# VectorE's order in an expert block: gated product and low part of x ahead of the split of the next w1

**Trace summary.** How to read it: one execution, slowest core, us unless ns; L and a number is a source line. 1 busy time by engine, 2 the same in 40 slices (tenths; PEclk the granted TensorE clock), 3 DMA queues, 4 the chain that set the end, 5 groups by cost and what they waited for, 6 DMA issues and landing times. The chain is left out here.

```text
span 1692.5 us, 20764 instructions
## 1 busy us (share of the span) xinstructions
PE 1405.1 (83%) x6658; PEld 985.6 (58%) x6659; DVE 1082.2 (64%) x1228; ACT 687.1 (41%) x759; POOL 128.6 (8%) x112
## 2 busy tenths in 40 slices
PE   3888989369927999999997299799994599999980
PEld 2454555234425888888885244388642488878770
DVE  2189999954377885686541802376435688888834
ACT  3201101041116774686441500166311577777732
POOL 0000000000001111111010200000000111112201
PEclk9999999679958999999998599899996699999995
DMA  9357455211028997797771800130100899999954
GB/s 333 109 199 266 150 208 211 112 49 53 38 92 326 390 399 266 279 399 292 260 285 69 304 21 0 40 60 2 38 25 26 313 386 398 399 398 397 400 208 186
DMA packets 155693, 354.91 MB, mean 210 GB/s; under 512 B 7697, under 2 KB 24833, under 8 KB 155649
## 3 DMA queue, kind: packets, MB, share of 16 engines
q1 hardware_dynamic: 139120, 298.68, 48.3%
q0 software_dynamic: 8784, 31.99, 5.0%
q10 hardware_dynamic: 7744, 23.68, 3.5%
HBM read 318.57 MB, written 35.75 MB: 209 GB/s over the span
## 5 line engine op out<-in xcount | busy, mean ns | idle before, releaser
L1349 DVE TENSOR_TENSOR W_LO<-WRAW,W_HI 128x2048 fp32r<-128x2048 f32 x192 | 433.6, 2288 | 131.0 <-ACT W_HI L1273 130.8
L1273 ACT ACTIVATE W_HI<-WRAW 128x2048 fp32r<-128x2048 f32 x192 | 362.6, 1913 | 146.5 <-DMA WRAW<-in_moe_w 50.3
L1210 PE MATMUL PS<-W_HI,XLO 128*128 128x512 f32 x624 | 251.7, 403 | 17.3 <-DVE XLO L1358 17.3
L1212 PE MATMUL PS<-W_HI,XHI 128*128 128x512 f32 x624 | 246.4, 395 | 0.0
L1211 PE MATMUL PS<-W_LO,XHI 128*128 128x512 f32 x624 | 245.8, 394 | 0.0
L975 PE MATMUL PS<-HT,RING 128*128 128x512 f32 (+1 forms) x512 | 173.3, 495 | 6.8 <-DVEq L1046 6.8
L975 PEld LDWEIGHTS PS<-HT,RING 128*128 128x128 f32 x512 | 96.7, 193 | 86.2 <-issue 72.7
L1210 PEld LDWEIGHTS PS<-W_HI,XLO 128*128 128x128 f32 x624 | 119.0, 191 | 46.4 <-issue 17.4
L1210 PE MATMUL PS<-W_HI,HLO 128*128 128x512 f32 x312 | 127.0, 407 | 9.8 <-DVE HLO L1370 9.8
L1212 PEld LDWEIGHTS PS<-W_HI,XHI 128*128 128x128 f32 x624 | 118.8, 190 | 26.1
L1211 PEld LDWEIGHTS PS<-W_LO,XHI 128*128 128x128 f32 x624 | 119.2, 191 | 23.6
(11 more groups left out here) (225 smaller groups left out, 1677.9 us busy)
## 6 DMA issues: line engine op xcount, KB each, us to landing
WRAW<-in_moe_w SPq DMA_DIRECT2D x192, 1024.0 KB, 11.0
RING<-in_w_mod SPq DMA_DIRECT2D x24, 2048.0 KB, 14.6
moe_out<-YO ACTq DMA_DIRECT2D x39, 512.0 KB, 6.3
RING<-in_conv_pw SPq DMA_DIRECT2D x16, 512.0 KB, 5.3
moe_out<-NIL SPq DMA_DIRECT2D x15, 512.0 KB, 12.7
ROWS<-rows_of_layer SPq DMA_DIRECT2D x12, 512.0 KB, 6.1
RING<-in_attn_w_qkv SPq DMA_DIRECT2D x3, 2048.0 KB, 15.9
moe_in<-RING SPq DMA_DIRECT2D x10, 512.0 KB, 2.6
```

What stands on the lines that cost most here:

```text
L1210: pe.matmul(to, lo, W_HI[:, q, at:at + 512], start=start, stop=False)
L1212: return pe.matmul(to, hi, W_HI[:, q, at:at + 512], start=False, stop=stop)
L1273: nc.scalar.activation(part(W_HI, q, p), part(WRAW, q, p), ACT.Copy).then_inc((w2_hi if q == 2 else w_hi)[L], 1)
L1349: nc.vector.tensor_tensor(part(W_LO, q, p), part(WRAW, q, p), part(W_HI, q, p).bitcast(F32), ALU.subtract).then_inc(lo[L], 1)
```

**Old kernel.**

| | before |
|---|---|
| median of 3 runs | 1693.92 us (1693.85 to 1697.52) |
| the profiled execution, its own time | 1694.35 us |
| span of its trace | 1692.5 us |
| PE busy (x6658) | 1405.1 us (83%) |
| DVE busy (x1228) | 1082.2 us (64%) |
| ACT busy (x759) | 687.1 us (41%) |
| weight splits on DVE, L1349, x192 | 433.6 us, 2288 ns each |
| weight splits on ACT, L1273, x192 | 362.6 us, 1913 ns each |
| weight loads, x192 of 1024 KB | 11.0 us to landing (median) |
| DMA, mean over the span | 210 GB/s |

**Reference program.**

```python
def moe(h, w_router, router_bias, w1, w3, w2):
    shp = h.shape
    ht = h.reshape(-1, shp[-1])
    T = ht.shape[0]
    idx, gate = route(ht, w_router, router_bias)
    A = T * TOP_K
    flat_e = idx.reshape(-1)
    flat_t = jnp.repeat(jnp.arange(T, dtype=jnp.int32), TOP_K)
    flat_g = gate.reshape(-1)
    order = jnp.argsort(flat_e)
    se = flat_e[order]
    counts = jnp.bincount(flat_e, length=N_EXPERTS)
    padded = (counts + MOE_BLOCK - 1) // MOE_BLOCK * MOE_BLOCK
    pend = jnp.cumsum(padded)
    pstart = pend - padded
    cstart = jnp.cumsum(counts) - counts
    dest = pstart[se] + jnp.arange(A, dtype=jnp.int32) - cstart[se]
    n_slots = -(-A // MOE_BLOCK) * MOE_BLOCK + N_EXPERTS * MOE_BLOCK
    n_blocks = n_slots // MOE_BLOCK
    slot_tok = jnp.zeros((n_slots,), jnp.int32).at[dest].set(flat_t[order])
    slot_gate = jnp.zeros((n_slots,), jnp.float32).at[dest].set(flat_g[order])
    blk_e = jnp.minimum(jnp.searchsorted(pend, jnp.arange(n_blocks, dtype=jnp.int32) * MOE_BLOCK, side='right'),
                        N_EXPERTS - 1)

    def expert_block(args):
        e, tok, g = args
        xb = ht[tok]
        hid = jax.nn.silu(xb @ w1[e]) * (xb @ w3[e])
        return (hid @ w2[e]) * g[:, None].astype(ht.dtype)

    yb = lax.map(expert_block, (blk_e, slot_tok.reshape(n_blocks, MOE_BLOCK), slot_gate.reshape(n_blocks, MOE_BLOCK)))
    out = jnp.zeros_like(ht).at[slot_tok].add(yb.reshape(n_slots, -1))
    return out.reshape(shp)
```

**Modification.** VectorE's instructions in one step of the block loop change their order. Before, the low part of the next w1 was made first, then the gated product of block b-1, then the low part of x of block b. After, the gated product and the low part of x come first, and the low part of w1 behind them. No instruction is added or taken away, and the other engines' programs are the same.

```diff
--- before.py
+++ after.py
@@ -1378,9 +1378,9 @@
 
                     def block_step(b):
                         before, load = load_of(dve, b - 1), load_of(dve, b)
-                        split_new(before, load, 0)
                         hid(b - 1)
                         x_lo(b)
+                        split_new(before, load, 0)
                         split_new(before, load, 1)
                         if isinstance(b, int) and b == 1:
                             split_lo(0, 2)
```

**Outcome.** Change in run time: +0.96%.

With the new order the kernel took 1711.25 us (median of 4 runs, 1707.67 to 1715.57) against 1694.49 us beside it: 1.0096 times the time before, 95% interval 1.0064 to 1.0129. The four runs lie in two pairs, 1707.67 and 1708.18 us, and 1714.32 and 1715.57 us. The profiled execution is the one of 1707.67 us: its span is 1705.9 us, 13.4 us more than before, at the same mean granted clock (0.911 against 0.912). So the traces can account for 13.4 of the 16.8 us between the medians; the rest lies in the upper pair, of which there is no trace.

What follows compares the result with a forecast made beforehand. The prediction took TensorE and the weight stream as joint limits; three stretches of 4.7, 5.2 and 4.7 us summed to 14.6 us more, a little taken off, giving 1708 us, range 1699 to 1712 us.

Steps and rivals of the forecast that it cites:

- That two limits meet here, TensorE's and the stream's: In the expert blocks, TensorE needs about 17.7 us; weights at about 400 GB/s make a block with a new expert 18.4 us.
- That w1 would be freed about 4.3 us later in the first layer, 5 us later in the gap near 693 us and 4.3 us later in the second layer: Raw w1 buffer before each full stretch: freed later, as its low part waits behind x's; 4.3 to 5 us each.
- Three restarts of 4.7, 5.2 and 4.7 us, 14.6 in all: Full stretches from 536, 693 and 1352 us: each loses 4.3 to 5 us by later restart plus 0.4 us.
- That the stream "is full from there on" and restarts only once: Weight stream after the gap: full from the restart on, so it can't make up the roughly 4.3 us delay.
- The 0.4 us that w1's low part behind x's costs TensorE directly, once per full stretch: Full stretches: from the end of w1's high part to TensorE's start takes 0.4 us more, once per stretch.
- The way to no slowdown, 1695 us: Loads have enough slack to swallow the later restart; only the 0.4 us terms stay, 1695 us; chance within 0.3% 0.12.

**Why the prediction was right.**

The main cause of the slowdown: VectorE makes the low part of w1 later, this part is the last reader of the one raw w1 buffer, and the next load of w1 waits for it, in front of a weight stream that runs at its full rate of about 400 GB/s afterwards and can't catch up. With the new order the kernel took 1711.25 us against 1694.49 us, 16.8 us more. With the new order and nothing changed but that the first half of w1 is loaded as soon as that half of the buffer is free, it took 1700.63 us. With the old order and nothing changed but a later start of w1's load, it took 1717.51 us. With half the weight bytes loaded, so that the stream had slack, the two orders took 1690.39 and 1688.49 us, 1.9 us apart.

- *That two limits meet here, TensorE's and the stream's.* Right. TensorE alone gives blocks of 17.7 us, which the half loads keep throughout, and the full stream gives 18.4 us. Once the stream is full in the second layer the new order costs little: from block 4 to block 13 a block took 18.42 us before and 18.55 us after. Most of the loss arises where the stream had stood, and in the blocks just behind.
- *That w1 would be freed about 4.3 us later in the first layer, 5 us later in the gap near 693 us and 4.3 us later in the second layer.* Right: 4.4, 5.0 and 4.1 us. The path was right too: in block 1 of either layer the wait that ended last before w1's low part was the one for ScalarE's high part of x.
- *Three restarts of 4.7, 5.2 and 4.7 us, 14.6 in all.* The places are right and the sum is near, the terms are not. Block outputs show 5.8 us to block 5 of layer 0 (counted from 0) (6.46 less 0.65 us), 3.1 us from there to block 12 (9.57 less 6.46 us), and 3.7 us in layer 1 (13.63 less 9.90 us). Of the 3.1 us, 1.5 went again: 0.5 in the repeated blocks and 1.0 in the layer's last. So the expert loops hold 11.1 us of the 14.6 that were forecast for them. The span's other 2.5 us lie outside the loops, 0.65 ahead of them and 1.85 between the layers, and no run explains these; in the traces of the variants the part ahead is 0.5 to 1.6 us longer than before, and the part between the layers differs by -0.5 to +1.0 us. Nor does a trace show the upper pair of runs (1714.32 and 1715.57 us), which lifts the median from about 1708 to 1711 us. That the forecast of 1708 us came so near is in part luck.
- *That the stream "is full from there on" and restarts only once.* This step was too simple. After the first gap the new order has dips that the old one lacked: from 560 to 640 us the stream ran at 382 GB/s on average and not at 399, and at 600 us at 336 instead of 389. They fit a w1 buffer that is freed late again in each new block while the queue is short: when each half of w1 was loaded as soon as its own half was free, 2.2 us ahead of the whole, they went (392 GB/s at 556 us and 396 at 600 us). That kernel took 10.6 us less by the medians and 6.3 us less inside the loops of the traces, 5.5 of them in layer 0 and only 0.8 in layer 1. Why layer 1 kept 2.9 of its 3.7 us stays open; the new order also frees w3's buffer later there, by 2.4 us, and this kernel does not change that.
- *The 0.4 us that w1's low part behind x's costs TensorE directly, once per full stretch.* Right in size where the traces show it: TensorE's first matmul of block 1 came 0.4 us later in layer 0 and 0.1 us later in layer 1, counted from the low part of x of block 0.
- *The way to no slowdown, 1695 us* (the loads have slack and swallow the later restart) did not happen with full loads, and did with half loads.
- Not in the prediction was the lower clock. In block 1 of layer 0 TensorE did the same first 24 matmuls in 8.14 us instead of 7.02, since it ran at the lower clock for longer: 1.1 of that layer's 7.4 us arose there.
- Not foreseen was what either move does alone. With only the gated product moved ahead of w1's low part the kernel took 1706.58 us, 10.8 us over its own reference: the product waits for TensorE to end its w3 product, and w1's low part ended 3.3 us later in block 1 of layer 0, but x's low part and with it TensorE's start came later too, so this is not simply the larger share of the loss. To take x's high part ahead on ScalarE as well did not help (1708.94 us), since then ScalarE waits for TensorE to turn x before it makes w1's high part.

**What to carry to other kernels.**

A queue of work in program order holds back not only the results behind a wait, but also the buffers that those results free: before moving an instruction back, ask who is waiting for what it reads, not only for what it writes. Where a load stream is full for hundreds of microseconds, look at the short gap just ahead of the full stretch: here loads issued 4.1 to 5.0 us later in three such gaps cost 3.1 to 5.8 us each, though TensorE's waits at the start of a product name a split and not a load. And a buffer that is loaded in parts can be freed in the same parts: that alone gave back 7.5 us between the profiled executions, and 10.6 us between the medians, without touching the order.

**What the runs showed of the hardware.**

The weight stream of this one core ran at 398 to 399 GB/s for whole stretches (399 GB/s from 560 to 640 us and 398 GB/s from 1372 to 1600 us, before the change). An estimate from that: 6.3 MB of an expert at 400 GB/s are 15.7 us, and with the output and the gather of x, 0.5 MB each, a block comes to 18.3 us; measured were 18.4 us. The Trainium skill, in "Perfetto Trace Analysis", section "Roofline", says that a core working alone can pull more than its 358 GB/s share, up to about 435 GB/s by its 16 DMA engines. By that statement the trace agrees: 399 GB/s at a DMA share of 1.04.

TensorE came back from the gap with the slower of its two clocks: it stood still from 532 to 536 us, the granted clock of 536 to 540 us was 0.50, that is 1.2 GHz of the two levels 1.2 and 2.4, and from 544 us on it was 1.00 again. Before the change it had begun again at 535.24 us, and the clock was 0.71 in 536 to 540 us. At the lower clock its 128x512 matmuls began 0.43 us apart, at the full one 0.23 us. The first product of that step, 24 matmuls without a pause, took 7.02 us before (535.24 to 542.26 us) and 8.14 us after (536.26 to 544.40 us). These 1.1 us belong to the 5.8 us of the first stretch. In layer 1 the clock was 0.50 behind the gap both before (1348 to 1352 us) and after (1360 to 1364 us), and from TensorE's start to the block's output it took 20.5 and 20.6 us.
